# Weights of a projection job loaded in five parts instead of one, in a fused RWKV-7 and gated-attention layer

## The chip, the cores and the metric

The kernel runs on one core of one Trainium2 chip. The metric is the device time of one execution in microseconds (us), the median of several runs. The engines are TensorE (PE: matmuls; PEld: its weight loads), VectorE (DVE), ScalarE (ACT), GpSimd (POOL) and SyncE (SP, here the queue that issues most DMAs).

## The reference, cut to what matters

One layer of a hybrid decoder in float32, for a prompt of 1024 tokens and 8 single-token samples that share the weights (D_MODEL 1024):

```
xn   = rmsnorm(h)
proj = xn @ w_in                      # r, k, v, decay and rate inputs; q, k, v of the gated attention; two merge gates
h   += (sigmoid(gate_a) * rwkv7(...) + sigmoid(gate_b) * gla(...)) @ w_o
h   += (silu(g) * u) @ ffn_w_down,    # g, u = rmsnorm(h) @ ffn_w_gu
y    = rmsnorm(h)
```

`gla` is a chunked gated linear attention over 4 heads, `rwkv7` a recurrence over 16 heads of 64 channels. Each head's state is an output too.

## The kernel before, in words

All data lie in one SBUF arena. The normalised input `XN` (8 tiles of 128 channels by 1040 columns: 1024 prompt tokens, 8 samples, 8 previous tokens) stays there. The weights of whatever is projected next go to one place, `WB` (128 partitions by 6144 floats), which is not double buffered.

The five engines run programs of their own that meet at semaphores. [...] The projections write three PSUM banks; `done[b]` counts the finished jobs of bank b, `out_of[b]` their evacuations. The order of the work is fixed by hand:

- **Start**: squares and norm, then two low-rank projections (jobs 1 to 3).
- **Gated attention**, a hardware loop over 4 heads of 6 jobs each (L533): a tiny product with `GA2`, two gate projections (part B of `WB`, columns 4096 to 6144), the values (part V, 2048 to 4096, counted by `g_vps`), the keys (part K, 1024 to 2048), the queries (part Q, 0 to 1024), then chunk by chunk the attention, the sample states and a last job for the norm. Before each head TensorE waits for `gw_loaded` and for `g_head`, which VectorE sets when it begins that head (L1200).
- **Pairs** of RWKV heads, 8 of them. Pair 0 is written out; pairs 1 to 7 are a hardware loop of TensorE (some 16 chunk steps of the pair before, 3 slots each, with the products of this pair spread between them in the order W, A, K, R, N, V; then `chunk_products`: transposes, Gram matrices, the block inverse, and between its levels the 24 products of the merge gate, `merge_gate` L671). A pair's weights are columns 0 to 4224 of `WB`: R 0, K 1024, V 2048, G (merge gate) 3072, and 128 columns L at 4096, which the W and A products read. The products of slot 0 of a loop iteration stand behind the first chunk step, and ahead of the first of them stands the one gate on the weights, `pw` (L618).
- Then the sample states, the output projection, the feed-forward layer and the final norm, which the change doesn't touch.

SP loads a head's weights in one DMA of 3072 KB when the query job of the head before is done (L415 to L418: `done[2]` at `h * 6 + 2`; for head 0 when the first low-rank job is done), pair 0's when the query job of head 3 is done (L420), and the weights of pair i in one DMA of 2112 KB when the merge-gate job of pair i - 1 is done (L423, L424). That is the last job of the pair that reads `WB`. Each engine's loop for the pairs begins with small copies of parameters (L1452 to L1454 on VectorE).

In the program of VectorE, `chunk_side` (L1342 to L1350) copies what a chunk step left in PSUM (L1343 the right-hand side, L1346 the solution U, L1350 the new state), and TensorE's next stage waits for each copy. Behind it in each slot, `first_phase` does the elementwise work of the new pair, among it the decay sum: L1279 and the scan L1280.

Of the kernel before, what the change touches and what calls it, by code (L numbers as in the profile page):

```python
# [41 lines left out]
NP = D // P  # L42
# [45 lines left out]
def hybrid_step(nc, xT, prevT, gains, consts, w_lo, w_glo, mu_lo, w_gla, w_gla2, glapar, w_pair, par,  # L88
                gla_s, wkv_s, w_o, w_gu, w_d, yT, shT, wkvp, glap, wkvs, glas):
    with ExitStack() as ctx:  # L90
# [21 lines left out]
        def sem(name):  # L112
            return ctx.enter_context(nc.semaphore(name))
# [168 lines left out]
        glo_ready = sem("glo_ready")  # L282
        mu_ready = sem("mu_ready")

        gw_loaded = sem("gla_weights_loaded")
        gs_loaded = sem("gla_state_loaded")
        gw_used = sem("gla_weights_used")
        g_abs = sem("gla_abs_done")
# [24 lines left out]
        g_stored = sem("gla_stored")  # L313
        g_head = sem("gla_head_done")

        pw = sem("pair_weights_loaded")
        pw_used = sem("pair_weights_used")
        p_start = sem("pair_buffers_free")
        kk_ready = sem("kk_ready")
# [82 lines left out]
        @block.sync  # L402
        def _(sp):
            for kt in range(KT):
                sp.dma_start(XN[:, kt, 0:TS], xT[kt, :, :]).then_inc(x_loaded, 16)
            sp.dma_start(CON, consts[:, :]).then_inc(con_loaded, 16)
            sp.dma_start(N_WLO, w_lo.rearrange("p (k n) -> p k n", n=128)).then_inc(lo_w_loaded, 16)
            sp.dma_start(N_WGLO, w_glo.rearrange("p (k n) -> p k n", n=16)).then_inc(lo_w_loaded, 16)
            sp.dma_start(XN[:, :, TS:XC], prevT[:, :, :]).then_inc(par_loaded, 16)
            sp.dma_start(PAR[:, :, 0:10], par[:, :, :]).then_inc(par_loaded, 16)  # L410
            sp.dma_start(GAINS, gains[:, :, :]).then_inc(par_loaded, 16)
            sp.dma_start(MULO[:, 0:1], mu_lo[:, :]).then_inc(par_loaded, 16)
            sp.dma_start(GPAR, glapar[:, :]).then_inc(par_loaded, 16)

            with sp.Fori(0, GH) as h:  # L415
                sp.wait_ge(done[2], h * PER_GLA + (J_GLA - 1))
                sp.dma_start(WB, w_gla[h, :, :]).then_inc(gw_loaded, 16)
                sp.dma_start(GA2[0:16, :], w_gla2[h, :, :]).then_inc(gw_loaded, 16)  # L418

            sp.wait_ge(done[2], J_PAIR - 1)  # L420
            sp.dma_start(WB[:, 0:WP], w_pair[0, :, :]).then_inc(pw, 16)
            with sp.Fori(1, NP) as i:
                sp.wait_ge(done[2], i * PER_PAIR + (J_PAIR - 3))  # L423
                sp.dma_start(WB[:, 0:WP], w_pair[i, :, :]).then_inc(pw, 16)  # L424

            sp.wait_ge(done[2], J_WO - 3)
            sp.dma_start(S0.rearrange("p a b -> p (a b)"), wkv_s[:, :]).then_inc(st_loaded, 16)

            sp.wait_ge(pairs_over, 1)
            for m in range(2):  # L430
                sp.dma_start(WOL[m], w_o[m, :, :].rearrange("p (k n) -> p k n", n=128)).then_inc(wo_loaded[m], 16)
            sp.wait_ge(state_new, 1)
            sp.dma_start(wkvs[:, :], S0.rearrange("p a b -> p (a b)")).then_inc(stored, 16)

            sp.wait_ge(mg_ready, 1)
            sp.wait_ge(stored, 16)
            for kt in range(KT):
                sp.dma_start(H[:, kt, :], xT[kt, :, :]).then_inc(h_loaded, 16)

            for q in range(2):  # L440
                sp.dma_start(WGL[q].rearrange("p k n -> p (k n)"), w_gu[0, :, q * D:(q + 1) * D]).then_inc(gu_loaded[q], 16)
            with sp.Fori(0, KT // 2 - 1) as g:
                for j in range(2):
                    sp.wait_ge(done[2], g * 2 + (J_WO + 1 + j))
                    sp.dma_start(WOL[j], w_o[g * 2 + (2 + j), :, :].rearrange("p (k n) -> p k n", n=128)
                                 ).then_inc(wo_loaded[j], 16)
            with sp.Fori(1, FT) as ft:
                for q in range(2):
                    sp.wait_ge(done[2], ft * 2 + (J_FFN - 1 + q))
                    sp.dma_start(WGL[q].rearrange("p k n -> p (k n)"), w_gu[ft, :, q * D:(q + 1) * D]  # L450
                                 ).then_inc(gu_loaded[q], 16)

            for j in range(2):
                sp.wait_ge(done[2], J_DOWN - 1 + j)
                sp.dma_start(WD0[j].rearrange("p k n -> p (k n)"), w_d[0, :, j * KH * P:(j + 1) * KH * P]
                             ).then_inc(wd0_loaded[j], 16)
            for m in range(1, KT):
                if m > 2:
                    sp.wait_ge(done[2], J_DOWN + m - 1)
                sp.dma_start(WD[m % 2].rearrange("p k n -> p (k n)"), w_d[m, :, :]).then_inc(wd_loaded[m % 2], 16)  # L460
            for kt in range(KT):
                sp.wait_ge(yn_ready, kt + 1)
                sp.dma_start(yT[kt, :, :], H[:, kt, :]).then_inc(stored, 16)
            sp.wait_ge(g_stored, 32 * GH)
            sp.wait_ge(s_stored, 16 * NP)
            sp.wait_ge(shift_stored, 16)
            sp.wait_ge(stored, 16 * (1 + KT))
# [28 lines left out]
        def _(pe):  # L496
            def mm(out, lhsT, rhs, start, stop):
                return nc.tensor.matmul(out, lhsT, rhs, start=start, stop=stop)  # L498

            def gate(s, value):  # L500

                pe.wait_ge(s, value)
                pe.nop(nofuse=True)
# [28 lines left out]

            with pe.Fori(0, GH) as h:  # L533
                j0 = h * PER_GLA + J_GLA
                gate(gw_loaded, h * 32 + 32)
                gate(g_head, h + 1)
                for b, (c0, n) in enumerate(XT):
                    gate(out_of[b], j0)
                    mm(bank[b][:, 0:n], GA2[0:16, :], GLO[0:16, c0:c0 + n], True, True).then_inc(done[b], 1)
                for vt in range(VT):  # L540
                    project(lambda kt: WB[:, G_B + vt * 1024 + kt * 128:G_B + vt * 1024 + kt * 128 + 128],
                            XN, XT, j0 + (1 + vt))
                for tt in range(9):
                    rows = P if tt < 8 else NS
                    if tt >= 2:
                        gate(g_v, h * 9 + (tt - 1))
                    for kt in range(KT):
                        last = mm(bank[3 + tt % 2][0:rows, 0:DV], XN[:, kt, tt * P:tt * P + rows],
                                  WB[:, G_V + kt * DV:G_V + (kt + 1) * DV], kt == 0, kt == KT - 1)
                    last.then_inc(g_vps, 1)  # L550
                project(lambda kt: WB[:, G_K + kt * 128:G_K + kt * 128 + 128], XN, XT, j0 + 3)
                project(lambda kt: WB[:, G_Q + kt * 128:G_Q + kt * 128 + 128], XN, XT, j0 + 4)

                for q in range(2):
# [59 lines left out]
            def projection(i, m):  # L614

                job, b, kt, count = PRODUCTS[m]
                c0, n = {"W": XT, "A": XT, "N": TB}.get(job, XB)[b]
                if m == 0:  # L618
                    gate(pw, i * 16 + 16)
                if job == "N" and b == 0:  # L620
                    gate(ksq, i + 1)
                if kt == 0:
                    gate(out_of[b], base(i) + (JOB[job] - 1))
                if job in "WA":
                    r = HALVES["WA".index(job)]
                    last = mm(bank[b][:, 0:n], WB[r, W_LORA:W_LORA + 128], LO[r, c0:c0 + n], True, True)
                elif job == "N":
                    last = mm(bank[b][:, 0:n], BONES, EM[:, c0:c0 + n], True, True)
                else:
                    w = {"K": W_K, "R": W_R, "V": W_V}[job] + kt * 128  # L630
                    last = mm(bank[b][:, 0:n], WB[:, w:w + 128], XN[:, kt, c0:c0 + n], kt == 0, kt == KT - 1)
                if kt == count - 1:
                    last.then_inc(done[b], 1)
# [34 lines left out]
                    gate(out_of[b], before)  # L668
                    mm(bank[b][:, 0:n], BONES, src[:, c0:c0 + n], True, True).then_inc(done[b], 1)

            def merge_gate(m, before):  # L671

                b, kt = divmod(m, KT)
                c0, n = XT[b]
                if kt == 0:
                    gate(out_of[b], before)
                last = mm(bank[b][:, 0:n], WB[:, W_G + kt * 128:W_G + kt * 128 + 128],
                          XN[:, kt, c0:c0 + n], kt == 0, kt == KT - 1)
                if kt == KT - 1:
                    last.then_inc(done[b], 1)  # L680

            def chunk_products(i, previous):
# [53 lines left out]
                for lv in range(len(LEVELS)):  # L736
                    fill = 6 * lv
                    for hf in range(2):
# [10 lines left out]
                        last.then_inc(inv_p, 1)  # L749
                        for _ in range(1 + hf):  # L750
                            if lv < LAST:
                                merge_gate(fill, job)
                            fill += 1
                    if lv == LAST:
                        gate(rkr, i + 1)
# [1 line left out]
                    for hf in range(2):  # L757
# [12 lines left out]
                        last.then_inc(inv_yd, 1)  # L770
                        for _ in range(1 + hf):
                            if lv < LAST:
                                merge_gate(fill, job)
                            fill += 1

            for m in range(SPREAD):
# [889 lines left out]
```

## Time and profile before

| | |
|---|---|
| median of 3 runs | 3007.09 us (3004.11 to 3009.99) |
| the profiled execution | 3008.8 us, its span 3006.9 us |
| TensorE | 2739.0 us busy, 91% of the span, mean granted clock 0.928 |
| VectorE, ScalarE | 886.5 us (29%), 590.1 us (20%) |
| DMA | 100.34 MB, 33 GB/s on average |
| norm and low-rank start | 0 to 85 us |
| four attention heads | 85 to 666 us, about 147 us each |
| pair 0 | 666 to 786 us |
| pairs 1 to 7 | 786 to 1918 us, about 162 us each |
| the rest | 1918 to 3007 us |

Times of the trace count from the start of the span. In answers that list pieces or instructions, the first number is the start and the second the duration. [...] "issue" as a releaser is time in which nothing that the profile records was waited for. "q1" is the ring of SP's DMAs, "q8" the one on which programs of the engines are fetched. A float32 matmul of the source appears as two instructions.

### The profile page before, as it was taken

The page shows a single profiled execution, that of the slowest core. Times are in us where ns is not written, and L with a number is a line of the kernel's source. Part 1 is how long each engine was busy: PE and PEld are TensorE (multiplying, and loading weights), DVE is VectorE, ACT ScalarE, POOL GpSimd, SP SyncE. Part 2 cuts the span into 40 slices and gives each one's busy share as a digit, 9 for nine tenths or more (in the row PEclk, how much of TensorE's full clock was granted, in tenths as well). Part 3 has the DMA queues.
Part 4 walks back from the last instruction along what each step waited for, and adds up shares of the span by engine and source line. Part 5 has one row for each costly group of instructions (what it writes and reads, how often), then busy time and mean ns, then how long its engine had stood idle before and what let it go on. Part 6 is the DMA issues. An engine that isn't in the chain of part 4 may idle for free.

```text
span 3006.9 us, 53896 instructions
## 1 busy us (share of the span) xinstructions
PE 2739.0 (91%) x23205; PEld 2051.1 (68%) x23205; DVE 886.5 (29%) x1624; ACT 590.1 (20%) x921; POOL 19.1 (1%) x26
## 2 busy tenths in 40 slices
PE   5979797979999999999999999828699999999997
PEld 3657575756666666757575756618699999986665
DVE  1121202024344353535253544472311111100001
ACT  2211212122131212121121212021322222200001
POOL 0000000000000000000000000010000000000000
PEclk9989897979898989999898989859899999999999
DMA  3010101010000000000000000012011111110111
GB/s 137 15 58 14 61 11 72 0 45 1 30 2 31 2 31 2 32 1 12 21 3 31 3 31 2 30 43 105 7 49 42 49 46 45 49 72 20 38 38 56
DMA packets 19128, 100.34 MB, mean 33 GB/s; under 512 B 4544, under 2 KB 4736, under 8 KB 15120
## 3 DMA queue, kind: packets, MB, share of 16 engines
q1 hardware_dynamic: 17328, 88.44, 8.3%
q0 software_dynamic: 1632, 9.21, 0.8%
q8 instruction: 159, 2.61, 0.4%
q14 instruction: 9, 0.07, 0.0%
HBM read 86.31 MB, written 11.34 MB: 32 GB/s over the span
## 4 chain that ended last, share of the span: by engine, by line
PE 89%; DVE 6%; issue 3%; ACT 2%; DMA 1%; DVEq 0%; SPq 0%; ACTq 0%
PE bank L498 89%; ACT arena L869 1%; DMA arena<-in_consts 0%; DVE arena L1259 0%; DVE arena L1261 0%; DVE arena L1414 0%; DVE arena L1172 0%; DVE arena L1550 0%; ACT L869 0%; DVE arena L1246 0%; DVE merged_low L1480 0%; DMA arena<-in_w_pair 0%; DVE arena L1569 0%; DVE x_low L1554 0%; DVE arena L1236 0%
## 5 line engine op out<-in xcount | busy, mean ns | idle before, releaser
L498 PE MATMUL bank<-arena 64*64 64x64 f32 (+9 forms) x19426 | 2142.0, 292 | 222.9 <-DVE arena L1508 58.0
L498 PEld LDWEIGHTS bank<-arena 64*64 64x64 f32 (+2 forms) x19426 | 1454.6, 155 | 908.5 <-issue 502.9
L498 PE MATMUL bank<-merged_high,gate_up_high 128*128 128x344 f32 x1056 | 338.6, 321 | 23.5 <-DVE gate_up_low L1539 23.5
L498 PE MATMUL bank<-x_low,gate_up_high 128*128 128x344 f32 x1056 | 338.0, 320 | 0.0
L498 PE MATMUL bank<-merged_high,gate_up_low 128*128 128x344 f32 x1056 | 337.9, 320 | 0.0
L869 ACT ACTIVATE arena<-arena 128x64 f32<-128x64 f32 (+7 forms) x289 | 178.2, 634 | 722.2 <-DVE arena L1565 309.5
L498 PEld LDWEIGHTS bank<-merged_high,gate_up_high 128*128 128x128 f32 x1056 | 199.0, 188 | 24.1 <-issue 24.1
L498 PEld LDWEIGHTS bank<-merged_high,gate_up_low 128*128 128x128 f32 x1056 | 199.0, 188 | 0.0
L498 PEld LDWEIGHTS bank<-x_low,gate_up_high 128*128 128x128 f32 x1056 | 198.9, 188 | 0.0
L869 ACT ACTIVATE arena<-bank,arena 128x348 f32<-128x348 f32 (+3 forms) x180 | 97.4, 548 | 350.3 <-PE bank L498 343.7
L869 ACT ACTIVATE arena<-bank 128x344 f32 (+4 forms) x114 | 51.5, 458 | 509.6 <-PE bank L498 309.8
L1539 DVE TENSOR_TENSOR gate_up_low<-arena,gate_up_high 128x1024 fp32r<-128x1024 f32 x44 | 53.8, 1225 | 306.6 <-ACT gate_up_high L1106 306.6
L869 ACT ACT_TABLE_LOAD x77 | 98.8, 1283 | 36.6 <-DVE arena L1308 19.1
L1565 DVE TENSOR_TENSOR arena<-bank,arena 128x344 f32 x24 | 12.4, 517 | 293.0 <-PE bank L498 293.0
L1106 ACT CAST gate_up_high<-arena 128x1024 fp32r<-128x1024 f32 x44 | 46.1, 1049 | 257.2 <-DMA arena<-in_w_gu 257.2
L1343 DVE COPY arena<-bank 128x64 f32<-128x64 f32 x128 | 28.7, 224 | 205.2 <-PE bank L498 205.0
L1350 DVE SCALAR_TENSOR_TENSOR arena<-bank,arena 128x64 f32<-128x64 f32 x128 | 36.3, 284 | 134.5 <-PE bank L498 134.0
L1421 DVE TENSOR_TENSOR arena<-bank,arena 128x512 f32<-128x512 f32 x80 | 55.3, 691 | 59.7 <-PE bank L498 58.8
L1437 DVE TENSOR_TENSOR arena<-arena,bank 128x512 f32<-128x512 f32 x64 | 44.0, 687 | 78.4 <-PE bank L498 78.4
L1346 DVE COPY arena<-bank 128x64 f32<-128x64 f32 x128 | 28.8, 225 | 129.2 <-PE bank L498 129.0
L498 PE MATMUL bank<-merged_high,wo_high 128*128 128x344 f32 x192 | 62.3, 325 | 4.6 <-DVE wo_low L1524 4.6
L1545 DVE TENSOR_TENSOR arena<-bank,arena 128x344 f32 (+1 forms) x66 | 33.9, 514 | 110.1 <-PE bank L498 110.1
(131 smaller groups left out, 1020.0 us busy)
## 6 DMA issues: line engine op xcount, KB each, us to landing
arena<-in_w_gu SPq DMA_DIRECT2D x44, 512.0 KB, 3.6
arena<-in_w_pair SPq DMA_DIRECT2D x8, 2112.0 KB, 8.2
arena<-in_w_gla SPq DMA_DIRECT2D x4, 3072.0 KB, 9.5
arena<-in_w_d SPq DMA_DIRECT2D x7, 1408.0 KB, 6.0
arena<-in_xT SPq DMA_DIRECT2D x16, 516.0 KB, 6.7
out_yT<-arena SPq DMA_DIRECT2D x8, 516.0 KB, 3.1
arena<-in_gla_s POOLq DMA_DIRECT2D x4, 1024.0 KB, 5.1
out_glas<-arena POOLq DMA_DIRECT2D x4, 1024.0 KB, 4.1
```

The source lines that it names most:

```text
L498: return nc.tensor.matmul(out, lhsT, rhs, start=start, stop=stop)
L869: return nc.scalar.activation(out, in_, func, bias=bias, scale=scale)
L1106: nc.scalar.copy(WGHR[q][:, :], WGL[q].rearrange("p k n -> p (k n)")).then_inc(gu_hi, 1)
L1343: V_.tensor_copy(RH, bank[3][:, 0:HD]).then_inc(rhs_ready, 1)
L1346: V_.tensor_copy(U, bank[4][:, 0:HD]).then_inc(u_ready, 1)
L1350: V_.scalar_tensor_tensor(SS[(c + 1) % 2], bank[5][:, 0:HD], DC[:, c:c + 1], SD, ALU.mult, ALU.add).then_inc(s_ready, 1)
L1421: V_.tensor_tensor(PP[:, cs, :], lx, over(CON[:, C_OFF + 64 * lv:C_OFF + 64 * lv + 64], 8), ALU.mult).then_inc(inv_c, 1)
L1437: V_.tensor_tensor(X_[:, cs, :], X_[:, cs, :], bank[5 + hf][:, :].rearrange("p (c t) -> p c t", t=CR), ALU.subtract).then_inc(inv_xr, 1)
L1539: V_.tensor_tensor(WGLR[q][:, :], WGL[q].rearrange("p k n -> p (k n)"), WGHR[q][:, :].bitcast(F32), ALU.subtract).then_inc(gu_lo, 1)
L1545: V_.tensor_tensor(ACTV[:, ft, c0:c0 + n], bank[b][:, 0:n], ACTV[:, ft, c0:c0 + n], ALU.mult).then_inc(out_of[b], 1)
L1565: V_.tensor_tensor(H[:, m, c0:c0 + n], bank[b][:, 0:n], H[:, m, c0:c0 + n], ALU.add).then_inc(out_of[b], 1)
```

## The change

The one DMA per head becomes five (`GA2`, B, V, K, Q) and the one DMA per pair becomes five (L, K, R, V, G), each with a semaphore of its own. A part is issued when the job that last read its columns is done; the wait in front of each is on SP. The loads of head 0 are issued without a wait, behind the other loads of the start. TensorE has a gate ahead of the first product that reads each part, so five on weights in a head where there was one, and five in a pair where there was one. The gate on L stands where `pw` stood. The bytes and the places are the same as before.

```diff
@@ -282,7 +282,7 @@
         glo_ready = sem("glo_ready")
         mu_ready = sem("mu_ready")
 
-        gw_loaded = sem("gla_weights_loaded")
+        gw_loaded = {part: sem(f"gla_weights_{part}_loaded") for part in ("A2", "B", "V", "K", "Q")}
         gs_loaded = sem("gla_state_loaded")
         gw_used = sem("gla_weights_used")
         g_abs = sem("gla_abs_done")
@@ -313,7 +313,7 @@
         g_stored = sem("gla_stored")
         g_head = sem("gla_head_done")
 
-        pw = sem("pair_weights_loaded")
+        pw = {part: sem(f"pair_weights_{part}_loaded") for part in "LKRVG"}
         pw_used = sem("pair_weights_used")
         p_start = sem("pair_buffers_free")
         kk_ready = sem("kk_ready")
@@ -412,16 +412,62 @@
             sp.dma_start(MULO[:, 0:1], mu_lo[:, :]).then_inc(par_loaded, 16)
             sp.dma_start(GPAR, glapar[:, :]).then_inc(par_loaded, 16)
 
-            with sp.Fori(0, GH) as h:
+            def gla_part(h, part, c0, c1):
+                sp.dma_start(WB[:, c0:c1], w_gla[h, :, c0:c1]).then_inc(gw_loaded[part], 16)
+
+            def pair_part(i, part, c0, c1):
+                sp.dma_start(WB[:, c0:c1], w_pair[i, :, c0:c1]).then_inc(pw[part], 16)
+
+            sp.dma_start(GA2[0:16, :], w_gla2[0, :, :]).then_inc(gw_loaded["A2"], 16)
+            gla_part(0, "B", G_B, WG)
+            gla_part(0, "V", G_V, G_B)
+            gla_part(0, "K", G_K, G_V)
+            gla_part(0, "Q", G_Q, G_K)
+            with sp.Fori(1, GH) as h:
+                sp.wait_ge(done[2], h * PER_GLA + (J_GLA - 3))
+                sp.nop(nofuse=True)
+                sp.dma_start(GA2[0:16, :], w_gla2[h, :, :]).then_inc(gw_loaded["A2"], 16)
+                gla_part(h, "B", G_B, WG)
+                sp.wait_ge(g_vps, h * 9)
+                sp.nop(nofuse=True)
+                gla_part(h, "V", G_V, G_B)
+                sp.wait_ge(done[2], h * PER_GLA + (J_GLA - 2))
+                sp.nop(nofuse=True)
+                gla_part(h, "K", G_K, G_V)
                 sp.wait_ge(done[2], h * PER_GLA + (J_GLA - 1))
-                sp.dma_start(WB, w_gla[h, :, :]).then_inc(gw_loaded, 16)
-                sp.dma_start(GA2[0:16, :], w_gla2[h, :, :]).then_inc(gw_loaded, 16)
-
+                sp.nop(nofuse=True)
+                gla_part(h, "Q", G_Q, G_K)
+
+            sp.wait_ge(done[2], J_PAIR - 3)
+            pair_part(0, "L", W_LORA, WP)
+            sp.wait_ge(g_vps, GH * 9)
+            sp.wait_ge(done[2], J_PAIR - 2)
+            pair_part(0, "K", W_K, W_V)
             sp.wait_ge(done[2], J_PAIR - 1)
-            sp.dma_start(WB[:, 0:WP], w_pair[0, :, :]).then_inc(pw, 16)
-            with sp.Fori(1, NP) as i:
-                sp.wait_ge(done[2], i * PER_PAIR + (J_PAIR - 3))
-                sp.dma_start(WB[:, 0:WP], w_pair[i, :, :]).then_inc(pw, 16)
+            pair_part(0, "R", W_R, W_K)
+            pair_part(0, "V", W_V, W_G)
+            pair_part(0, "G", W_G, W_LORA)
+
+            def next_pair(i, before, gate_job):
+                sp.wait_ge(done[2], before + JOB["A"])
+                sp.nop(nofuse=True)
+                pair_part(i, "L", W_LORA, WP)
+                sp.wait_ge(done[2], before + JOB["K"])
+                sp.nop(nofuse=True)
+                pair_part(i, "K", W_K, W_V)
+                sp.wait_ge(done[2], before + JOB["R"])
+                sp.nop(nofuse=True)
+                pair_part(i, "R", W_R, W_K)
+                sp.wait_ge(done[2], before + JOB["V"])
+                sp.nop(nofuse=True)
+                pair_part(i, "V", W_V, W_G)
+                sp.wait_ge(done[2], before + gate_job)
+                sp.nop(nofuse=True)
+                pair_part(i, "G", W_G, W_LORA)
+
+            next_pair(1, base(0), JOB["V"] + 1)
+            with sp.Fori(2, NP) as i:
+                next_pair(i, base(i - 1), JOB["V"] + 3)
 
             sp.wait_ge(done[2], J_WO - 3)
             sp.dma_start(S0.rearrange("p a b -> p (a b)"), wkv_s[:, :]).then_inc(st_loaded, 16)
@@ -532,14 +578,16 @@
 
             with pe.Fori(0, GH) as h:
                 j0 = h * PER_GLA + J_GLA
-                gate(gw_loaded, h * 32 + 32)
+                gate(gw_loaded["A2"], h * 16 + 16)
                 gate(g_head, h + 1)
                 for b, (c0, n) in enumerate(XT):
                     gate(out_of[b], j0)
                     mm(bank[b][:, 0:n], GA2[0:16, :], GLO[0:16, c0:c0 + n], True, True).then_inc(done[b], 1)
+                gate(gw_loaded["B"], h * 16 + 16)
                 for vt in range(VT):
                     project(lambda kt: WB[:, G_B + vt * 1024 + kt * 128:G_B + vt * 1024 + kt * 128 + 128],
                             XN, XT, j0 + (1 + vt))
+                gate(gw_loaded["V"], h * 16 + 16)
                 for tt in range(9):
                     rows = P if tt < 8 else NS
                     if tt >= 2:
@@ -548,7 +596,9 @@
                         last = mm(bank[3 + tt % 2][0:rows, 0:DV], XN[:, kt, tt * P:tt * P + rows],
                                   WB[:, G_V + kt * DV:G_V + (kt + 1) * DV], kt == 0, kt == KT - 1)
                     last.then_inc(g_vps, 1)
+                gate(gw_loaded["K"], h * 16 + 16)
                 project(lambda kt: WB[:, G_K + kt * 128:G_K + kt * 128 + 128], XN, XT, j0 + 3)
+                gate(gw_loaded["Q"], h * 16 + 16)
                 project(lambda kt: WB[:, G_Q + kt * 128:G_Q + kt * 128 + 128], XN, XT, j0 + 4)
 
                 for q in range(2):
@@ -615,8 +665,8 @@
 
                 job, b, kt, count = PRODUCTS[m]
                 c0, n = {"W": XT, "A": XT, "N": TB}.get(job, XB)[b]
-                if m == 0:
-                    gate(pw, i * 16 + 16)
+                if b == 0 and kt == 0 and job in "WKRV":
+                    gate(pw["L" if job == "W" else job], i * 16 + 16)
                 if job == "N" and b == 0:
                     gate(ksq, i + 1)
                 if kt == 0:
@@ -668,10 +718,12 @@
                     gate(out_of[b], before)
                     mm(bank[b][:, 0:n], BONES, src[:, c0:c0 + n], True, True).then_inc(done[b], 1)
 
-            def merge_gate(m, before):
+            def merge_gate(i, m, before):
 
                 b, kt = divmod(m, KT)
                 c0, n = XT[b]
+                if m == 0:
+                    gate(pw["G"], i * 16 + 16)
                 if kt == 0:
                     gate(out_of[b], before)
                 last = mm(bank[b][:, 0:n], WB[:, W_G + kt * 128:W_G + kt * 128 + 128],
@@ -749,7 +801,7 @@
                         last.then_inc(inv_p, 1)
                         for _ in range(1 + hf):
                             if lv < LAST:
-                                merge_gate(fill, job)
+                                merge_gate(i, fill, job)
                             fill += 1
                     if lv == LAST:
                         gate(rkr, i + 1)
@@ -770,7 +822,7 @@
                         last.then_inc(inv_yd, 1)
                         for _ in range(1 + hf):
                             if lv < LAST:
-                                merge_gate(fill, job)
+                                merge_gate(i, fill, job)
                             fill += 1
 
             for m in range(SPREAD):
```

## Rows read from the trace of the kernel before

**Rows 1.** Chain that ended last, share of the span by engine.
```profile
PE 89%; DVE 6%; issue 3%; ACT 2%; DMA 1%; DVEq 0%; SPq 0%; ACTq 0%
```

**Rows 2.** Waits of TensorE, whole span: total us, times, longest us.
```profile
PE bank L498 <- issue: 33.4, 6, 6.1
PE bank L498 <- DVE arena L1200: 32.2, 4, 9.9
...
PE bank L498 <- DMA arena<-in_w_pair: 3.2, 1, 3.2
```

**Rows 3.** Chain (start, us) at the starts of pairs 1, 2 and 6.
```profile
779.51 8.99 DMA arena<-in_w_pair
...
945.01 5.48 issue
...
1593.70 5.42 issue
```

**Rows 4.** DMA issues: form, count, KB each, median us to landing.
```profile
arena<-in_w_gu SPq DMA_DIRECT2D x44, 512.0 KB, 3.6
arena<-in_w_pair SPq DMA_DIRECT2D x8, 2112.0 KB, 8.2
arena<-in_w_gla SPq DMA_DIRECT2D x4, 3072.0 KB, 9.5
```

**Rows 5.** SP's weight loads before pair 0: start us, us.
```profile
66.13 0.35 SPq L417 DMA_DIRECT2D arena<-in_w_gla  x1
...
173.90 0.35 SPq L417 DMA_DIRECT2D arena<-in_w_gla  x1
...
613.23 0.35 SPq L421 DMA_DIRECT2D arena<-in_w_pair  x1
```

**Rows 6.** Chain in order of time: low-rank projections, begin of head 1 and of pair 0.
```profile
49.27 30.78 PE bank L498 x96
...
226.14 93.49 PE bank L498 x342
...
666.51 2.65 PE bank L498 x4
```

**Rows 7.** Timeline 775 to 790 us: begin of pair 1.
```profile
786.29 0.23 DVE L1343 COPY arena<-bank 128x64 f32<-128x64 f32 x1
...
788.83 1.50 PE L498 MATMUL bank<-arena 64*128 64x348 f32 x2 [3.25 <-DMA arena<-in_w_pair]
```

**Rows 8.** Stretches: us; busy PE, PEld, DVE, ACT, POOL; granted clock; DMA share, GB/s.
```profile
174.00:180.00 6.00, 3.44 (x25) 2.88 (x24) 1.79 (x4) 1.58 (x3) 0.00 (x0) 1.00 0.89 329
788.20:805.00 16.80, 16.17 (x75) 8.74 (x76) 4.22 (x7) 4.90 (x10) 0.00 (x0) 0.50 0.00 1
```

**Rows 9.** Stretch 779 to 785.6 us, columns as in rows 8.
```profile
779.00:785.60 6.60, 6.58 (x144) 5.23 (x142) 3.87 (x7) 0.45 (x1) 0.00 (x0) 1.00 0.80 284
```

**Rows 10.** Timeline of VectorE, chunk steps 1 and 2 in pair 1.
```profile
797.00 0.22 DVE L1343 COPY arena<-bank 128x64 f32<-128x64 f32 x1 [2.69 <-PE bank L498]
...
800.28 0.23 DVE L1346 COPY arena<-bank 128x64 f32<-128x64 f32 x1
...
806.00 0.23 DVE L1343 COPY arena<-bank 128x64 f32<-128x64 f32 x1 [3.35 <-PE bank L498]
807.62 0.22 DVE L1346 COPY arena<-bank 128x64 f32<-128x64 f32 x1 [1.39 <-PE bank L498]
```

**Rows 11.** DMA rings, 945 to 948 us: packets, MB, share of 16 engines.
```profile
q1 hardware_dynamic: 42, 0.44, 34.4%
q8 instruction: 2, 0.03, 8.1%
```

**Rows 12.** DMA rings, 1594.6 to 1597 us.
```profile
q8 instruction: 2, 0.03, 9.0%
q1 hardware_dynamic: 15, 0.00, 0.4%
```

**Rows 13.** Matmul forms of TensorE, 676 to 700 us (pair 0): busy, mean ns, idle.
```profile
L498 PE MATMUL bank<-arena 128*128 128x346 f32 x61 | 18.1, 454 | 0.0
```

## The prediction

> **What bounds the kernel now.** I read the chain of work that ended last first: 89% of it is TensorE, 1% is DMA [rows 1]. So a load can be worth something only where TensorE waits for it, and I went from there to TensorE's waits over the whole span. Only one of them names a weight load of this change: 3.2 us, once, in pair 1 [rows 2]. Two more lie where a load might hide: 33.4 us in six waits of the kind "issue", which are the starts of pairs 2 to 7 [rows 2, 3], and 32.2 us in four waits at the starts of the heads, for VectorE's L1200 [rows 2].
>
> The third view sets the time of issue against the time of use. The load of head 1 goes out at 173.9 us, lands some 9.5 us later, at 183.4, and the head begins at 226.1 [rows 4 to 6]: 43 us to spare, and heads 2 and 3 repeat it. Pair 0's goes out at 613.2, lands at 621.4, and is read at 666.5 [rows 4 to 6]. Head 0's goes out at 66.1 and lands at 75.6, while TensorE is in its low-rank projections until 80.05 [rows 4 to 6]. Pair 1's is different: out at 779.5, first product at 788.8 after 3.25 us of idling [rows 3, 7]. In pairs 2 to 7 the load goes out as far ahead, but TensorE stands still for 5.4 to 6.1 us at the loop's jump back, and begins about 11.3 us after the issue, with the load long landed (8.2 us).
>
> **What the change does, part by part.**
>
> *Heads and pair 0.* The parts are issued 50 to 100 us earlier than they are now, under a wait for VectorE or an attention phase that hid the whole load already. Worth 0. Head 0's 3 MB now start behind the start's own loads on the same queue, in whose order they stand last, so nothing at the start waits longer. If the cover went (if a head's begin waited for nothing else), 9.5 us a head would be the most at stake; it doesn't go.
>
> *The wait in pair 1.* L, K, R and V of pair 1 are issued during pair 0's projections. Only G is left at 779.5, 512 KB that land in some 3.6 us [rows 4] and are first read in the merge gate, half a pair later. L, the first part that is read, is there about 100 us early. The 3.25 us go [rows 7]. What is next? The product's other gate is a bank's evacuation by L1431, which belongs to pair 0's work ahead of its last two updates. The chunk step after it needs VectorE's copy at 786.29 [rows 7], and ahead of that step stand two products, some 1.2 us from 785.6 on. So I take the whole 3.2; the ends are 2.3 (nothing runs before that copy is made, at 786.5) and 3.3.
>
> *The clock behind it.* [...] Does it stay at 1.00 without the wait? At 174 to 180 us TensorE was busy for only 3.44 of 6.00 us, in waits of 1.3 us and less, and kept 1.00 [rows 8]. The begin of pair 1 without the load's wait is far denser than that, so I say yes. At twice the clock 16.17 us of work take 8.1. But one thing is hidden now that then isn't: in chunk step 1 VectorE has the decay sum between two copies that TensorE waits for, so they come 3.28 us apart (797.00 and 800.28) where the next step has them 1.62 apart (806.00 and 807.62, full clock) [rows 10]. At half clock TensorE fills the 3.28 us with products; at full clock it runs dry for about 3.28 - 1.62 = 1.66 us. So 8.1 - 1.7 = 6.4 us, with ends 0 (the clock falls anyway) and 8.1.
>
> [...]
>
> *Loop starts of pairs 2 to 7.* They wait 5.4 to 6.1 us for nothing that the profile records [rows 2, 3], and the program ring q8 moves two packets in them. At the start of pair 2 the data ring was still at work (34.4%) and the two took 8.1% of 16 x 3 us, or 1.94 us each [rows 11]. At that of pair 6 the data ring was idle but for 0.4%, and they took 9.0% of 16 x 2.4 us, 1.73 us each [rows 12]; the waits were 5.48 and 5.42 us [rows 3]. So the data load is not what makes the jump long. After the change only G is in flight at 939, and landed before the jump. I take 5.42 for all six: 33.4 - 6 x 5.42 = 0.9 us. Ends: 0, and 1 us a jump (each packet at half of 1.94) or 6 us. The fall of the clock behind each jump stays.
>
> *The gates.* In TensorE's program a head has 4 gates more and a pair 4 more: 4 x 4 + 8 x 4 = 48. In pair 0's projections there is one gate to 16 matmul instructions; 61 of one form take 18.1 us, 0.297 us each, with no idle time between them [rows 13], so a gate whose semaphore is there costs nothing that can be seen. The other bound is a gate that stops the queue altogether: from the landing to the first product took 0.34 us (779.51 + 8.99 = 788.50, 788.83) [rows 3, 7], 48 of them 16 us. The first case is by far the nearer, since all the new gates are open when reached: I take 0.01 each, 0.5 us.
>
> *SP.* It issues 60 DMAs in place of 16, at 0.35 us each [rows 5], spread over 1700 us of waiting, and nothing else is queued on it that is needed in that time. Its waits come in the order in which TensorE finishes the jobs, so no part is kept back by one behind it. POOL's queue isn't touched. The DMA traffic beside TensorE's work costs nothing by the rows: with the DMA engines 80% busy TensorE was busy for 6.58 of 6.60 us [rows 9].
>
> **The sum.** 3.2 + 6.4 + 0.9 - 0.5 = 10.0 us less. The profiled execution took 3008.8 us, 1.7 above the median of the runs, so 2998.8 for it and **2997** for the median. A measurement of this kernel can tell some 0.2% (6 us) from no change.
>
> **The rivals.**
>
> - *The clock falls all the same* in pair 1 (the idle is short but the first products and chunk steps are loose). Then only 3.2 + 0.9 - 0.5 = 3.6 us come: 3003.5, no difference that counts. For it: the clock does fall at every other begin of a pair. Against: each of those has 5.4 us of idling before it.
> - *The jumps get shorter too*, since nothing else is on the DMA engines when the program is fetched: up to 5 us more than I took, 2992. [...] Against it stand rows 11 and 12: the packets took the same with and without the load beside them.
> - *Another wait takes the load's place* in pair 1: ScalarE's or VectorE's first work of the pair comes when it does now, TensorE waits there instead, and both gap and clock stay. Then 0 to 1 us: 3006.5.
> - *Slower.* A pair's program is fetched again in each iteration, piece by piece, while it runs. Today the load falls beside one such piece, at the end of a pair. With the change four loads of up to 512 KB fall beside pieces in its first two thirds. If a piece comes late, TensorE runs out of program as at the jump: 5.4 us, and some 6.4 behind it at the lower clock, 11.8 us an event. One event gives back the gain, from two on the kernel is slower: 3007.1 - 10.0 + 2 x 11.8 = 3021. For it: the same DMA engines serve both. Against: while 2.1 MB were loaded, TensorE's program never ran dry [rows 9].
>
> **How the numbers follow.** My forecast 0.65; clock falls 0.11; jumps shorter 0.10; another wait 0.09; slower 0.05. Faster takes in the forecast and the jumps, 0.75, and a little of the clock case. The range 2990 to 3004 runs from the forecast with shorter jumps and no VectorE stall (2997 - 5 - 1.7 = 2990) to the case in which the clock falls (3003.5); it leaves out the last two rivals and the tails of the others. The height of single runs (3004 to 3010) moves the forecast by 2 or 3 us within it. Faster 0.77, same 0.18, slower 0.05.
>
> **What would show each step.** TensorE's wait for the pair weights is gone from its waits, and no wait of over 1 us stands at 786; the stretch of 17 us behind it has clock 1.00, and pair 1 is about 9.6 us shorter; in chunk step 1 TensorE waits 1 to 2 us for L1346. Six "issue" waits remain at about 5.4 us, 32.5 in all, with the low clock behind them. Heads, pair 0 and everything from pair 7's end on take what they take now. I am wrong if the waits at the heads change, if new idle time on TensorE shows up inside a pair's first phase, or if pair 1 starts at the half clock again.

## The result, and the profile after

| | before | changed |
|---|---|---|
| median of 4 runs | 3006.78 us | 2980.55 us |
| lowest to highest | 3004.11 to 3009.99 | 2979.20 to 2981.79 |
| the profiled execution | 3008.8 us, span 3006.9 | 2981.79 us, span 2979.9 |
| mean granted clock | 0.928 | 0.935 |

The ratio is 0.9912 (95% interval 0.9895 to 0.9929): 26 us faster, where 10 were forecast (2997, range 2990 to 3004). The sign was right and the size was not.

The page of the changed kernel, its chain and its loads; the columns are those of [rows 1] and [rows 4]:

```profile
PE 89%; DVE 6%; issue 2%; ACT 2%; DMA 0%; DVEq 0%; SPq 0%; ACTq 0%
...
arena<-in_w_pair SPq DMA_DIRECT2D x32, 512.0 KB, 3.6
...
arena<-in_w_gla SPq DMA_DIRECT2D x8, 1024.0 KB, 4.9
...
arena<-in_w_gla SPq DMA_DIRECT2D x8, 512.0 KB, 3.8
```

TensorE's share of the chain is what it was. TensorE's waits over the whole span, as in [rows 2]:

```profile
PE bank L544 <- DVE arena L1252: 32.2, 4, 9.9
...
PE bank L544 <- issue: 20.0, 6, 3.5
```

There is no line for the pair weights any more, and the heads' waits are the same 32.2 us to the tenth. But the six "issue" waits at the jumps are 20.0 us where they were 33.4 [rows 2]. That line was forecast at 32.5.

The chain in order of time (start us, us), the scan of pair 1 and the six jumps, to set beside [rows 3]:

```profile
792.26 1.32 issue
...
935.71 3.43 issue
...
1095.67 2.98 issue
...
1253.97 3.31 issue
...
1413.51 3.43 issue
...
1573.54 3.54 issue
...
1733.78 3.25 issue
```

The begin of pair 1, VectorE and TensorE, to set beside [rows 7, 10]:

```profile
790.43 0.23 DVE L1395 COPY arena<-bank 128x64 f32<-128x64 f32 x1 [1.38 <-PE bank L544]
...
791.38 2.29 DVE L1332 TENSOR_TENSOR_SCAN arena<-arena 128x1024 f32<-128x1024 f32 x1
...
793.59 0.20 DVE L1398 COPY arena<-bank 128x64 f32<-128x64 f32 x1
...
793.93 6.48 PE L544 MATMUL bank<-arena 64*64 64x64 f32 x63 [0.97 <-DVE arena L1398]
```

And the clock behind that begin, to set beside [rows 8] (columns as there):

```profile
786.00:805.00 19.00, 18.03 (x157) 10.43 (x156) 8.20 (x21) 6.02 (x14) 0.00 (x0) 1.00 0.02 5
```

TensorE runs on at a granted clock of 1.00, the full clock of these traces (157 matmul instructions in 19 us, where it did 75 in 16.8 us at 0.50), and waits once, for L1398 (L1346 of before) behind the scan. From the trace, VectorE's first copy in each pair (L1454, now L1506) comes at 786.0 and 945.7 us before and at 786.3 and 936.4 after: pair 1 takes 159.7 and 150.1 us, 9.6 less.

**Where the 27.0 us of the span went.** 9.6 us are pair 1. The waits at the jumps give 33.4 - 20.0 = 13.4. Of the other 4.0, 3.2 are work that runs faster behind the jumps: from the end of the wait to the next jump, pairs 2 to 7 take 940.1 us together before and 936.9 after. The last 0.8 or so lie mostly behind pair 7, where the two kernels are the same. The page's costliest group, the matmuls on the arena, shows the faster work, first before, then changed:

```profile
L498 PE MATMUL bank<-arena 64*64 64x64 f32 (+9 forms) x19426 | 2142.0, 292 | 222.9 <-DVE arena L1508 58.0
```

```profile
L544 PE MATMUL bank<-arena 64*64 64x64 f32 (+9 forms) x19426 | 2130.8, 291 | 207.5 <-DVE arena L1560 58.1
```

The same 19426 instructions are busy for 11.2 us less. By stretches, TensorE is busy for 7.1 us less in pair 1 (155.5 and 148.4), 3.3 less in pairs 2 to 7 and 1.1 less behind them. The 3.2 us are small against what one kernel does from one execution to the next: in a second profile of the changed kernel (experiment 5) pairs 2 to 7 take 933.0 us. But over all profiles with a loop they order as the waits do: 933.0 to 937.6 us in the five whose waits at the jumps come to 19 to 22 us, and 938.0 to 941.4 in the four with 26 to 33. Start, heads and pair 0 give nothing (665.6 us before, 665.7 after, up to pair 0's begin).

### The profile page after: what moved, and what is told of

It reads as the page before. It is cut to its first block, busy times and chain, and to the rows that moved or that the text cites. A ratio compares the mean times of both kernels' runs of the same rounds, so it can differ in the third digit from the quotient of the medians.

```text
span 2979.9 us, 54123 instructions
## 1 busy us (share of the span) xinstructions
PE 2727.5 (92%) x23205; PEld 2044.6 (69%) x23205; DVE 885.9 (30%) x1624; ACT 589.4 (20%) x921; POOL 19.1 (1%) x26
## 4 chain that ended last, share of the span: by engine, by line
PE 89%; DVE 6%; issue 2%; ACT 2%; DMA 0%; DVEq 0%; SPq 0%; ACTq 0%
PE bank L544 89%; ACT arena L921 1%; DMA arena<-in_consts 0%; DVE arena L1311 0%; DVE arena L1313 0%; DVE arena L1466 0%; DVE arena L1224 0%; DVE arena L1602 0%; ACT L921 0%; DVE arena L1298 0%; DVE merged_low L1532 0%; DVE arena L1621 0%; DVE x_low L1606 0%; DVE arena L1288 0%; DVE arena L1458 0%
## 5 line engine op out<-in xcount | busy, mean ns | idle before, releaser
L1398 DVE COPY arena<-bank 128x64 f32<-128x64 f32 x128 | 28.7, 224 | 124.4 <-PE bank L544 124.2
```

The costliest lines, as they stand in the source:

```text
L1398: V_.tensor_copy(U, bank[4][:, 0:HD]).then_inc(u_ready, 1)
```

## The experiments

Two theories for the 13.4 us. **A**: TensorE's program is fetched by the same DMA engines as the weights; a load that runs at the loop's end holds the fetches back. **B**: the gates that were added (`gate` in the kernel: a wait for a semaphore and an empty instruction) shift TensorE's program against the pieces in which it is fetched. "before" in the ratios is the kernel before, run on the same chip beside them (3005.2 and 3005.8 us).

### 1. The changed program of TensorE, the old time of the load

```diff
 def next_pair(i, before, gate_job):
-    sp.wait_ge(done[2], before + JOB["A"])
+    sp.wait_ge(done[2], before + gate_job)
     sp.nop(nofuse=True)
     pair_part(i, "L", W_LORA, WP)
-    sp.wait_ge(done[2], before + JOB["K"])
-    sp.nop(nofuse=True)
     pair_part(i, "K", W_K, W_V)
...
-    sp.wait_ge(done[2], before + gate_job)
-    sp.nop(nofuse=True)
     pair_part(i, "G", W_G, W_LORA)
```

> TensorE's program is that of the changed kernel, but all five parts of a pair go out together at the merge-gate job, where the one load of before went out. Theory A (a load that runs at the loop's end holds back the fetch of TensorE's program, because both are on the same DMA engines): the six waits at the jumps come back to 5.4 us each, some 33 in all instead of 20.0, with 17 to 20 us of low clock behind them, while pair 1 keeps its gain because L and K land first; so about 2981 + 17 = 2998 us. Theory B (the four gates more in a pair shift TensorE's program against the pieces in which it is fetched, and that shortened the jumps): waits at the jumps 20 us in all, 2981 us.

2994.27 us, ratio 0.9963 (0.9949 to 0.9977). Its waits of TensorE:

```profile
PE bank L536 <- issue: 28.1, 6, 5.0
```

With the same program on TensorE as the changed kernel, the jumps are 8.1 us longer together and the kernel is some 14 us slower. That is against B as the whole cause, and for A. The height was over-expected: 28.1 and not 33, for 2.1 MB issued at the same place either way. This kernel differs from the one before in three things, five loads for one, rows of 4 KB for rows of 16.9 KB, and the gates, and no run tells which of them the 5.3 us belong to. Pair 1 kept its gain, as expected, since L and K land first.

### 2. The old program of TensorE in the pairs, the new times of the loads

```diff
-pw = {part: sem(f"pair_weights_{part}_loaded") for part in "LKRVG"}
+pw = sem("pair_weights_loaded")
...
-if b == 0 and kt == 0 and job in "WKRV":
-    gate(pw["L" if job == "W" else job], i * 16 + 16)
+if m == 0:
+    gate(pw, i * 80 + 80)
...
-if m == 0:
-    gate(pw["G"], i * 16 + 16)
```

> TensorE's pair program is that of before (one gate on one semaphore, now counting all five parts), only SP issues the parts early as in the changed kernel; the heads are as in the changed kernel. Theory A: the waits at the jumps are 20 us in all, pair 1 begins without a wait since G lands by about 783, 2981 us. Theory B: they are 33 us as before, only pair 1's 9.6 us are gained, 2997 us. The gates by themselves: if they cost anything, this kernel is faster than the changed one by 32 times their price; I expect under 1 us.

2983.11 us, ratio 0.9933 (0.9917 to 0.995):

```profile
PE bank L544 <- issue: 21.5, 6, 3.9
```

The mirror image of experiment 1: without the 32 gates, but with the early loads, 33.4 - 21.5 = 11.9 of the 13.4 us at the jumps are there. So B isn't the main cause. But a small part of it is left. Two of the six jumps, with 3.80 and 3.88 us, took clearly longer than any of the changed kernel's (3.54 at most), here in the chain beside one of the others:

```profile
1093.55 3.80 issue
...
1254.02 3.34 issue
```

No load was moving then: part G was through 2.3 us or more ahead of each jump. The last fetch of TensorE's program ahead of the jump (a packet of q8) starts only 0.4 to 1.0 us before TensorE falls idle, where in the changed kernel it starts 1.9 to 2.6 us before. At the two long jumps it starts latest, 0.6 and 0.4 us before. The fetch ahead of the jump at 1093.55, from 1092.7 to 1093.1 us:

```profile
q8 instruction: 1, 0.02, 14.4%
```

So the added gates do move the program against its fetches, and that goes with 1.5 us of the 13.4. And the gates cost nothing that can be seen: the kernel without them isn't the faster one. It also says that five semaphores are not needed in the pairs; nearly all of the gain is that the parts go out early.

### 3. A load beside the jump that nobody waits for

```diff
     pair_part(i, "G", W_G, W_LORA)
+    if not isinstance(i, int):
+        sp.wait_ge(extra, (i - 1) * 32)
+        sp.nop(nofuse=True)
+    sp.dma_start(at(52080, 1120), w_pair[i, :, 0:1120]).then_inc(extra, 16)
+    sp.dma_start(at(21500, 1220), w_pair[i, :, 1120:2340]).then_inc(extra, 16)
...
+sp.wait_ge(extra, 224)
```

> The changed kernel with two loads more at each merge-gate job, of 560 and 610 KB, into columns that nothing reads; with G that makes 1.7 MB at the loop's end, for which no product waits. Theory A: the jumps' waits rise from 20 to some 28 to 33 us in all, 2991 to 2998 us. Theory B: 20 us and 2981 us.

2991.77 us, ratio 0.9958 (0.9942 to 0.9975):

```profile
PE bank L551 <- issue: 26.4, 6, 4.5
```

A load that no instruction of TensorE depends on makes the kernel some 11 us slower. In the profiles it is 9.2: 6.4 at the jumps and 2.3 in TensorE's work between them. This is A with nothing else in it. At 26.4 us the waits stayed a little under what was expected.

With only the first of the two extra loads:

> As extra_load, but with the one extra load of 560 KB only: 1.07 MB at the loop's end, done about 0.3 us ahead of the jump if the rate is that of the other loads. Theory A: only the fetch that goes out ahead of the jump meets the load, not the one of the jump; the waits are between the two, 21 to 24 us in all against 20.0 and 26.4, some 2984 us. If it were the bytes and not the overlap in time that count: half way, 23 us.

One run: 2980.59 us (3005.78 for the kernel before beside it), and

```profile
PE bank L550 <- issue: 19.7, 6, 3.5
```

This was expected at 21 to 24 and is not above the changed kernel's 20.0. In this one execution twice the bytes at the loop's end cost nothing. In the trace the loads end 1.0 to 1.2 us before TensorE falls idle at the jump in five of six pairs, and the last fetch ahead of it starts 1.3 to 1.6 us before (1.9 to 2.6 in the changed kernel), so still in time.

### 4. The heads alone

```diff
-gate(pw["L" if job == "W" else job], i * 16 + 16)
+gate(pw, i * 16 + 16)
...
-sp.wait_ge(done[2], J_PAIR - 3)
-pair_part(0, "L", W_LORA, WP)
...
+sp.wait_ge(done[2], J_PAIR - 1)
+sp.dma_start(WB[:, 0:WP], w_pair[0, :, :]).then_inc(pw, 16)
+with sp.Fori(1, NP) as i:
+    sp.wait_ge(done[2], i * PER_PAIR + (J_PAIR - 3))
+    sp.dma_start(WB[:, 0:WP], w_pair[i, :, :]).then_inc(pw, 16)
```

> Only the heads' weights come in parts, the pairs are as before. Both theories say that the heads' loads were hidden in full: heads 146.8 us apart as before, and 3006.8 us. If the 16 gates in the heads' loop moved TensorE's later program (a form of theory B), the jumps would change here too, to 20 us in all and 2990 us.

3005.34 us against 3005.24, ratio 1.000 (0.9991 to 1.001). Half of the edit is worth nothing, as the times of issue and use said:

```profile
PE bank L516 <- issue: 33.4, 6, 6.2
...
PE bank L516 <- DMA arena<-in_w_pair: 3.2, 1, 3.2
```

### 5. Does G's load still cost something?

```diff
-sp.wait_ge(done[2], before + gate_job)
+sp.wait_ge(done[2], i * PER_PAIR + (J_PAIR - 2) + JOB["W"])
 sp.nop(nofuse=True)
 pair_part(i, "G", W_G, W_LORA)
```

> The changed kernel itself, beside the next three on one chip: 2981 us, waits at the jumps 20 us in all.

> The changed kernel with part G issued when the W job of its own pair is done, behind the jump, so that no weight load runs in the last 5 us ahead of a jump or in it. Theory A, in the form that only a load still running when the program is fetched costs something: G had landed 2.3 us ahead of the jump, so the waits stay at 3.0 to 3.5 us each, 20 in all, 2981 us. If the fetch that goes out about 2.2 us ahead of the jump was held back by G too, they fall by up to 1 us each, 14 to 18 in all, 2972 to 2978 us.

2977.32 us for the changed kernel and 2977.90 for this one, side by side; the jumps' waits are 19.3 and 19.0 us. G's last rows had landed some 2.5 us ahead of the jump. So a load that ends there costs nothing, and some 3.2 us is what a jump takes with no data moving at all.

### 6. The loop written out

```diff
-with pe.Fori(1, NP) as i:
+for i in range(1, NP):
     for s in range(SLOTS):
```

> The kernel before with TensorE's loop over pairs 1 to 7 written out, so that there is no jump. Each of the seven pairs then begins like pair 1: 3.2 us of waiting for the load, and low clock behind it. The jumps' waits fall from 33.4 us to 6 x 3.2 = 19 for the load: about 3005 - 14 = 2991 us, with 17 us of low clock at each begin still there. Rival: straight code can't be fetched as fast as it runs once a load is beside it, so new idle time of kind issue shows up inside the pairs, and it is not faster than 3005.

> The changed kernel with the same loop written out. No jump and no load to wait for: each of pairs 2 to 7 gains its wait of 3.3 us and the low clock behind it, which pair 1 shows at 6.4 us (9.6 less 3.2): 6 x 9.7 = 58 us, 2923 us. Against unrolled_before the change is then worth some 68 us (7 x 9.6), and in the kernel as it stands most of that is covered by the jumps. Rival: the clock falls at the begins for another reason (sparse products), then only 6 x 3.3 = 20 us, 2961 us.

The kernel before, written out: 2971.99 us, ratio 0.9888 (0.9872 to 0.9905). The changed one, written out: 2926.41 us, ratio 0.9735 (0.9719 to 0.9751), the fastest of this study by 51 us against the changed kernel beside it. Stretches at the begins of pairs 1 to 6, kernel before written out (columns as in [rows 8]):

```profile
787.00:801.00 14.00, 13.78 (x72) 7.14 (x72) 4.20 (x7) 3.50 (x7) 0.00 (x0) 0.52 0.00 1
945.00:959.00 14.00, 13.03 (x116) 7.49 (x115) 6.31 (x12) 4.80 (x10) 0.00 (x0) 1.00 0.01 2
1097.00:1111.00 14.00, 14.00 (x73) 7.39 (x73) 4.22 (x7) 4.57 (x9) 0.00 (x0) 0.52 0.00 0
1255.00:1269.00 14.00, 14.00 (x73) 7.27 (x74) 4.22 (x7) 3.77 (x9) 0.00 (x0) 0.53 0.00 1
1412.00:1426.00 14.00, 12.81 (x113) 7.37 (x114) 5.66 (x11) 4.81 (x10) 0.00 (x0) 1.00 0.01 1
1564.00:1578.00 14.00, 13.98 (x73) 7.56 (x74) 4.22 (x7) 4.68 (x9) 0.00 (x0) 0.54 0.00 0
```

and its first products in pairs 1 to 3 and 6 (timeline of TensorE):

```profile
787.22 91.10 PE L498 MATMUL bank<-arena 64*128 64x348 f32 x794 [2.86 <-DMA arena<-in_w_pair]
...
944.54 7.09 PE L498 MATMUL bank<-arena 64*128 64x348 f32 x52 [2.25 <-DMA arena<-in_w_pair]
...
1096.76 91.18 PE L498 MATMUL bank<-arena 64*128 64x348 f32 x794 [2.13 <-DMA arena<-in_w_pair]
...
1564.02 91.17 PE L498 MATMUL bank<-arena 64*128 64x348 f32 x794 [1.70 <-DMA arena<-in_w_pair]
```

Every pair now waits for its load, as expected, but 17.1 us in all and not 22 (seven waits of 1.7 to 3.0). Two things were not expected. The low clock comes in five of the seven begins: pairs 2 and 5 waited 2.25 and 2.26 us and kept 1.00, pair 6 waited 1.70 and did not. And this kernel is 19 us faster than I said. Its profiled execution was its fastest, 2966.42 us, with a span 42.2 us below that of the kernel before. The waits are 33.4 + 3.2 - 17.1 = 19.5 us less where I had 14. TensorE's work makes up the rest: it is busy for 2739.0 - 2714.6 = 24.4 us less, and a little idle time appears where the clock is full. From the end of its wait to the next wait, TensorE needs 150.1 us in pairs 2 and 5, whose begins keep the full clock, and 155.0 to 155.1 in pairs 1, 3, 4 and 6; behind a jump it needed 155.7 to 157.5. I had left the low clock at each begin as it was, and it cost less. In the changed kernel written out all seven begins run at 1.00, as here for pairs 2 and 7:

```profile
936.00:955.00 19.00, 18.03 (x157) 10.54 (x156) 8.06 (x21) 6.15 (x14) 0.00 (x0) 1.00 0.02 5
1686.00:1705.00 19.00, 18.03 (x160) 10.43 (x158) 8.33 (x20) 5.83 (x13) 0.00 (x0) 1.00 0.01 2
```

Each pair takes 150.1 us there, against 152.3 (a wait, no low clock) and 157 to 158 us (a wait and low clock) in the other. So low clock at a begin costs about 157.3 - 152.3 = 5 us in that kernel. Written out, the change is worth 2971.99 - 2926.41 = 45.6 us; in the loop it was worth 26.

## Why the prediction was wrong

**The step that failed** is "So the data load is not what makes the jump long. [...] I take 5.42 for all six: 33.4 - 6 x 5.42 = 0.9 us." It measured 33.4 - 20.0 = 13.4, beyond its upper end of 6 too. The numbers of the rows under it were read right, and they answer the wrong question. I compared two pairs of fetches *after* the jump, one, as I took it, beside the data load and one behind its end [rows 11, 12], found them equally long, and took the load for harmless. But what the load does happens ahead of the jump. These are the DMA rings from the load's issue to just before the jump, kernel before (939 to 945 us):

```profile
q1 hardware_dynamic: 102, 1.72, 83.3%
```

and changed kernel (930 to 935.7 us):

```profile
q1 hardware_dynamic: 144, 0.52, 30.5%
q8 instruction: 1, 0.02, 1.3%
```

The changed kernel fetches one piece of program in that time. The kernel before fetches none, with the data ring at 83.3%. Behind the jump it is the other way round. Before, 944.9 to 950.5:

```profile
q8 instruction: 2, 0.03, 4.3%
```

changed, 935.6 to 939.15:

```profile
q8 instruction: 1, 0.02, 2.4%
```

So the two packets at each jump, which I took for what a jump needs, were one that came late and one for the jump. By the starts of the q8 packets in the traces, the changed kernel has one 1.9 to 2.6 us ahead of TensorE falling idle, at all six jumps, and the next 0.3 to 0.9 us behind it. The kernel before has none in the last 7.5 us ahead of it, and then two that start 1.0 to 1.8 us behind it, at most 0.2 us apart. In both of the pairs that I compared they start 1.0 to 1.2 us behind it, while the last rows of the load come in: these end 1.8 us behind it in pair 2 and 1.4 us in pair 6. The stretch of [rows 12] begins 0.9 us behind the jump, too late to show that; from 1594.0 to 1595.2 us the data ring is at 46.6%. The first of the two came late in both pairs, and therefore they looked alike. The stretch ahead of the jump shows the difference: elsewhere in the last third of a pair a fetch comes every 5.2 to 8.2 us in both kernels, and there 8.5 to 9.5 us pass without one in the kernel before. The experiments with the extra loads fit this. Starting 1.3 us or more before the jump, the fetch costs nothing; starting 0.4 to 0.6 us before it, some 0.5 us (the two long jumps of experiment 2); starting at the jump it costs 1 us a jump (extra_load), and starting 1.0 to 1.8 us behind it, 2.2 us (before).

**The rival that was priced too low.** The rival of the shorter jumps had the right direction, at a chance of 0.10 and a price of 5 us more: with loads beside the jump the six waits were 28.1, 26.4 and 33.4 us (experiments 1 and 3, the kernel before), without one 20.0, 21.5 and 19.0 (the changed kernel, experiments 2 and 5). The delay is not that of a single row. The data packets of the load are its rows: the 102 from 939 to 945 us carried 1.72 MB, 16.9 KB each, and took 83.3% of 16 x 6 us, 0.78 us each. The kernel of experiment 2 has the pair program of the kernel before and no load at the jump, and its fetch starts 0.4 to 1.0 us ahead of the jump; in the kernel before it starts 1.0 to 1.8 us behind it. So it came some 2 us later, longer than one row takes. Where it starts is where a load ends: in the kernel before as the one load ends, in extra_load as the last of the three ends (from 0.1 us ahead of the jump to 0.2 us behind it), in experiment 1 as the fourth of the five ends (0.2 to 0.6 us behind the jump, with the fifth still to run). That a fetch waits for the end of a load is my reading of these times. No run tests it, and none shows by what it would be held. The reading leaves open why the fetch of experiment 1 doesn't start already when the third load ends, some 1 us ahead of the jump.

**What held, term by term.** *The wait in pair 1 and the clock behind it*: forecast 3.2 + 6.4 = 9.6 us, measured 9.6. The 6.4 start from the 16.17 us for which TensorE was busy at a granted clock of 0.50 behind the wait [rows 8], where it was 1.00 ahead of it [rows 9]. That the 6.4 came out to the tenth is in part luck: TensorE's work shrank by 7.1 us where I had 8.1, and its idle time apart from the load's wait grew by 1.0 where I had 1.7. The stall that the full clock uncovers in VectorE's scan was forecast at 1.66 and shows as 1.3 us in the chain at 792.3 (0.97 in the timeline row). *Heads and pair 0*: forecast 0, measured 0 (experiment 4 for the heads; pair 1 begins at 786.0 us before and 786.3 after). *Gates*: forecast 0.5 us of cost, not to be seen; that they move the program against its fetches, worth some 1.5 us at the jumps (experiment 2), I didn't have. *Clock behind the jumps*: forecast "stays", and it does fall at each (0.50 over 10 us that begin 4 to 9 us after TensorE falls idle, at all six jumps of both kernels), but TensorE's work behind them is 3.2 us shorter, a term that I didn't have. The sum of what was measured, with 0.8 us that no term of the change explains: 3.2 + 6.4 + 13.4 + 3.2 + 0.8 = 27.0.

The rivals of a clock that falls all the same in pair 1, of another wait in the load's place, and of a program that runs dry inside a pair have nothing in the trace: 1.00 behind the begin, no wait over 1 us at 786, and no "issue" wait beside the six.

## What to carry to other kernels

A load can cost time without anyone waiting for its data (some 11 us in extra_load). Where a large loop body is fetched anew in each pass (here 19 pieces of 16 KB in each of pairs 2 to 6, in both kernels), look at what the DMA engines do in the microseconds *ahead* of the jump back, count the program's fetches there, and keep bulk loads away from it; loading each part of a single buffer as soon as its last reader is through did both here: 13.4 us less at the jumps and the 3.2 us of the wait in pair 1. And price the jump itself: 3.2 us and the low clock behind it, six times, were worth nearly twice what the change brought (51 us against 28.5 on that chip), and writing out the loop removed them.

## What the runs showed of the hardware that I had not expected

- A jump back in TensorE's loop of some 2020 matmul instructions and as many weight loads takes 3.0 to 3.5 us with no load in the last 2.4 us ahead of it (the changed kernel, experiment 5), and up to 3.9 where the last fetch ahead of it starts late (experiment 2). It takes 4.3 to 4.6 us beside three loads of 1.7 MB in all (extra_load), 4.5 to 5.0 beside five loads of 2.1 MB in all (experiment 1), and 5.1 to 6.2 beside one load of 2.1 MB (the kernel before and experiment 4).
- Straight code of seven pairs was fetched as fast as it ran: neither kernel written out has an "issue" wait among TensorE's waits, with 143 pieces of 16 KB fetched on q8 in each.
- In one execution (unrolled_before) the granted clock fell to 0.50 after a wait of 1.70 us in pair 6 and stayed at 1.00 after 2.25 us in pair 2. The length of the wait alone didn't tell here.
